# Attention stream of a decoder layer: the order of scores and weighted sums on TensorE

### What is the reference?

```python
s = einsum(q, k) * scale - slope * dist              # scores
p = masked_softmax(s, mask)                          # exp, divided by its sum
o = einsum(p, v)                                     # weighted sum
return gb[0] * o_c + gb[1] * o_s + gb[2] * o_w       # c: compressed, s: selected, w: window
```

### What does the change do?

In the loop over the groups, TensorE is given the scores of group i+2 and then the weighted sum of group i; before, it was given the scores of group i+1 and then the weighted sum of group i. Two groups of scores are taken ahead of the loop in place of one. Buffers and semaphore waits stay as they are.

```diff
                         gen, done, total = None, 0, 1
                         score(0)
+                        score(1)
                         for i, e in enumerate(stream):
-                            if i + 1 < N_E:
-                                score(i + 1)
+                            if i + 2 < N_E:
+                                score(i + 2)
                             weighted(i)
                             if e.kind != "W":
                                 continue
```

### Where does the old version spend its time?

The page is one execution under the profiler, slowest core; times in us unless marked ns, Lnnn a source line. Parts: engine busy times, 40 slices in busy tenths (PEclk is TensorE's granted clock), DMA queues, the critical chain, the costliest instruction groups (busy, mean ns, idle before and its releaser), DMA issues. The chain is left out here.

```text
span 2889.5 us, 55451 instructions; the slowest of 8 cores (2878.5 to 2889.5 us)
## 1 busy us (share of the span) xinstructions
PE 2260.8 (78%) x18666; PEld 1387.7 (48%) x18666; DVE 1235.8 (43%) x2892; ACT 1385.2 (48%) x2216; POOL 473.9 (16%) x561
## 2 busy tenths in 40 slices
PE   1566666667957778888877777348999999999998
PEld 0233333233434444444444444145776777677775
DVE  3444444533144554443332321133554555455554
ACT  0333343343145667777777778132433444344432
POOL 3100000000043332222222202400011100110011
PEclk9888888889579999999999999878999999999999
DMA  9821222202231111101010000395001100111000
GB/s 208 162 64 64 64 73 64 70 30 46 33 60 50 58 55 47 55 31 49 31 49 17 31 23 31 112 168 108 31 31 45 45 30 31 35 50 35 30 16 30
DMA packets 103257, 163.24 MB, mean 56 GB/s; under 512 B 23924, under 2 KB 73412, under 8 KB 102728
## 3 DMA queue, kind: packets, MB, share of 16 engines
q1 hardware_dynamic: 59752, 127.78, 13.8%
q0 software_dynamic: 43232, 31.92, 8.5%
HBM read 149.64 MB, written 41.94 MB: 66 GB/s over the span
## 5 line engine op out<-in xcount | busy, mean ns | idle before, releaser
L946 ACT ACTIVATE at_PT<-psum 128x1024 bf16<-128x1024 f32 (+1 forms) x760 | 726.5, 984 | 272.6 <-PE psum L977 128.1
L1306 ACT ACTIVATE ph_A<-psum,pv 128x256 f32<-128x256 f32 x352 | 167.2, 475 | 585.9 <-PE psum L1269 584.5
L1269 PE MATMUL psum<-ph_hT,ph_wg 128*128 128x258 bf16 x2816 | 375.5, 275 | 30.7 <-DMA ph_wu<-w_ffn_up 30.7
L605 PE MATMUL psum<-pj_hT,pj_wbuf 128*128 128x512 bf16 x1280 | 348.2, 431 | 58.6 <-DVE pj_qn L753 37.3
L1275 PE MATMUL psum<-ph_hT,ph_wu 128*128 128x256 bf16 x2816 | 370.1, 273 | 0.0
L970 PE MATMUL psum<-at_qa,w_ksT 128*128 128x512 bf16 (+3 forms) x1152 | 341.3, 372 | 0.0
L1000 PEld LDWEIGHTS psum<-w_vsa,at_PT 128*128 128x128 bf16 x4224 | 172.0, 98 | 317.6 <-issue 311.9
L1250 PE MATMUL psum<-ph_wd,ph_act 128*128 128x512 bf16 x1408 | 310.1, 382 | 12.7 <-DMA ph_wd<-w_ffn_down 10.3
L1000 PE MATMUL psum<-w_vsa,at_PT 128*128 128x65 bf16 x4224 | 223.5, 194 | 115.9 <-ACT at_PT L946 111.4
L1269 PEld LDWEIGHTS psum<-ph_hT,ph_wg 128*128 128x128 bf16 x2816 | 274.3, 98 | 74.9 <-issue 31.7
L1275 PEld LDWEIGHTS psum<-ph_hT,ph_wu 128*128 128x128 bf16 x2816 | 275.1, 98 | 39.7
(11 more groups left out here) (192 smaller groups left out, 2789.6 us busy)
## 6 DMA issues: line engine op xcount, KB each, us to landing
pj_xs<-x SPq DMA_DIRECT2D x32, 512.0 KB, 3.7
pj_wa<-w_ada SPq DMA_DIRECT2D x16, 1024.0 KB, 6.6
at_xr<-x SPq DMA_DIRECT2D x32, 512.0 KB, 3.6
out<-at_xr SPq DMA_DIRECT2D x32, 512.0 KB, 2.7
ph_x1t<-out SPq DMA_DIRECT2D x32, 512.0 KB, 3.5
out<-ph_x1t SPq DMA_DIRECT2D x32, 512.0 KB, 2.7
ph_wg<-w_ffn_gate POOLq DMA_DIRECT2D x4, 1408.0 KB, 47.4
ph_wu<-w_ffn_up POOLq DMA_DIRECT2D x4, 1408.0 KB, 56.0
```

Source lines behind the costliest of these rows:

```text
L605: m = E.matmul(out=pbank(p), lhsT=w[:, kc, c0:c0 + 128], rhs=hT[:, kc, :], start=(kc == 0), stop=(kc == 7))
L946: E.activation(out=PT[i % 3][:, 0:e.width], in_=psum[:, (i % 2) * 1024:(i % 2) * 1024 + e.width], func=AF.Exp).then_inc(s_exp, 1)
L1269: m = E.matmul(out=gate_b(k)[:, 0:TBF + 2], lhsT=wg[:, kc, c * 128:(c + 1) * 128], rhs=hT[:, kc, :], start=(kc == 0), stop=(kc == 7))
L1306: E.activation(out=A0[k % 2][:], in_=gate_b(k)[:, 0:TBF], func=AF.Identity, scale=fw(0, c)).then_inc(s_A, 1)
```

### How fast was the old version?

| | us |
|---|---|
| time, median of 3 runs | 2906.54 (2894.64 to 3060.74) |
| profiled execution, its own time | 2891.05 |
| its span | 2889.5 |
| PE busy | 2260.8 (78%) |
| ACT busy | 1385.2 (48%) |
| exponentials (L946), 760 | 726.5 busy, 984 ns each; 272.6 idle before them |
| weighted sums (L1000), 4224 with 65 columns | 223.5 busy, 194 ns each; 115.9 idle before them |

### What was predicted before the run?

It took a handover between PE and ACT in the attention groups as the bound: 105 us of waits go, 10 come back, so 2906.5 - 100 = about 2807 us, between 2765 and 2860, chance 0.83 of over 2% faster.

### What happened to the run time?

The edit saved 4.1% of the run time.

| | before | after |
|---|---|---|
| median, us | 2908.17 | 2788.55 |
| ratio, 95% interval | | 0.9592 [0.9551, 0.9633] |
| span of the profiled execution, us | 2889.5 | 2783.6 |
| first to last start of the 760 exponentials, us | 816.6 to 1814.6 = 998.0 | 822.9 to 1707.4 = 884.5 |
| PE busy in the attention stage, us | 776.5 of 1001 | 758.3 of 889 |

The kernel is 4.1% faster. Ratios use undisturbed executions alone, so a median over all runs, or a profiled execution such as before's quick one of 2891 us, can lie some us off them. The exponentials end up 113.5 us closer together; the stages on either side keep their length (attention begins 6 us later in the profile after, feed-forward takes 1 us more). So the whole gain lies in the attention stage. The clock did not rise.

The account below looks back on a forecast made before the run.

Parts of the forecast that it names:

- The stretch is bound by a handover, not by work: Attention groups, 880 to 1820 us: no engine is full; PE waits 131 us, in 307 waits, for exponentials before weighted sums.
- An exponential takes 1.06 us, and 0.84 us of TensorE's work stand behind it: One pair of attention groups: exponential 3.18 / 3 = 1.06 us, then weighted sum and two score matmuls, 0.84 us.
- 105 us, 80% of the 131 us of waits in the stretch from 880 to 1820 us, go: PE's waits for exponentials before weighted sums: scores come 0.24 us or more earlier, so about 105 of 131 us go.
- The waits behind VectorE's read of the compressed branch grow by 10 us, as the weighted sums come later: PE's 57 us of waits for this read stay; each of 26 may grow by a few tenths, 10 us back.
- Net 95 to 100 us, 2807 us: Whole kernel: 105 us gained less 10 us back, so 2906.5 - 100 = about 2807 us.
- VectorE's chain behind the heads sets the pace, 2855 us: Rival without speedup: branch-closing sums 0.6 us later at 128 head units add 77 us to the 57; about 2855 us.
- The exponentials then run nearly back to back: Attention stretch: with scores earlier, the exponentials, or else PE, should run nearly without gaps.

### Why was the prediction right, and where it was off?

Main cause, shown: before, TensorE did the weighted sum of a group (0.24 us) and often (in 192 of the 336 groups named below) an out-projection matmul (0.21 us) between the end of that group's exponential and the scores of the next group but one, which ScalarE needed for its next exponential but one. That closed a loop of 2.37 us for two groups in which ScalarE worked for two exponentials and stood for 0.43 us. With the scores first these 0.45 us leave the loop, two groups take 1.91 us, and ScalarE runs without gaps. In the 336 intervals between plain groups (two tiles of the selected branch, no mask) the pitch, from the start of one exponential to that of the next, went from 1.174 to 0.965 us, which is 70 of the stage's 113.5 us. The other 43 us lie outside these groups, and their cause is open. With the old order put back in these groups alone, the pitch was 1.177 us and the kernel took 2848 us; with the weighted sum alone put back ahead of the scores 1.090; with half of it 1.038; with the new order in these groups alone the kernel took 2823 us.

- *The stretch is bound by a handover, not by work.* Right. TensorE (PE) waited 138.7 us for exponentials in the stage before and 26.3 after, with the same matmuls and a clock of 0.96 and 0.95.
- *An exponential takes 1.06 us, and 0.84 us of TensorE's work stand behind it.* The 1.06 is misread: it is a third of a row of 3.18 us in which three exponentials are merged, neither the length of one (1.02 us) nor the least distance between two starts (0.92). The 0.84 us are read rightly but are not the whole round, which is 2.37 us with the out-projection matmul. The forecast time does not use either.
- *105 us, 80% of the 131 us of waits in the stretch from 880 to 1820 us, go.* Right: 112.4 us of the 138.7 in the whole stage went, 81%. That these waits go is the mechanism; the 80% had no row behind it, and that it came out so near is luck.
- *The waits behind VectorE's read of the compressed branch grow by 10 us, as the weighted sums come later.* Right: 63.9 to 73.9 us. With the new order in the 336 plain groups alone they stayed at 63.3, and with it in all others alone they were 73.9, so it is the others that lengthen them. Which late weighted sum does it is not shown.
- *Net 95 to 100 us, 2807 us.* The mechanism was right, the size somewhat too small; measured 2789, about 120 less by the medians and 106 between the two profiled executions. The term left out is PE's own busy time, which the sum held constant: it fell from 776.5 to 758.3 us for the same 8,933 matmuls. The stage's sum is then 112.4 and 18.1 less, 10.0 and 8.6 more (other waits), 112 in all. A busy span holds the end of the last matmul before a stop, and there were 197 fewer stops for exponentials (318 before, 121 after), 0.09 us for each; that it comes from these ends is argued from the rows, not shown. The Trainium skill, "TensorE: Matmul & The Clock Gate", "Single matmul latency", gives (398 + 512) / 2.4 = 379 ns for one matmul of 512 columns; the trace agrees, 0.38 us. Its section "Back-to-back issue gap" gives about 216 ns as the isolated gap from one to the next, and about 131 ns in a stream of weight loads and matmuls; here two score matmuls, each with its own weight load, start 0.21 us apart, as by the first figure. So up to 0.17 us of a matmul's record stands alone before a stop.
- *VectorE's chain behind the heads sets the pace, 2855 us.* It did not happen. Of the weighted sums' waits for VectorE only those for the compressed branch grew; those for its reads of the other branches were 4.1 us before and 3.7 after.
- *The exponentials then run nearly back to back.* Right in plain stretches, 0.965 us apart where 0.92 is the least seen. Of ScalarE's remaining idle time, 170 us, most ended with a mask's matmul, 104 us with a diagonal mask's, and 23 us with unmasked scores.

Open: the other 43 us. Sorted by the group whose exponential ends the interval, 24.5 us lie before the second groups of the heads, 11.7 before compressed groups, 4.3 before the first groups of the heads, 3.1 before the remaining plain groups, and nothing net before the third and fourth groups. Putting back the old order at the first groups of heads 1 and 2 lost 18.6 us, as TensorE's waits for VectorE's read of the compressed branch grew from 73.9 to 94.9 us; at those of heads 0 and 3 it lost 13.2 us without longer waits there. So scores done ahead of TensorE's waits for VectorE seem to have a part in it, but how much of the 43 us this is stays open, and whether the two losses add up was not tried.

### What carries over to other kernels?

In a loop over two engines with two buffers, add up the round trip from one buffer's release to its next use, and ask which work of the busy engine stands in it without need: what is not needed for the next handover goes behind it. The sign for it here was that both engines stood in turn for each other, with TensorE busy for 78% of the stage and ScalarE for 73%; the order alone, with no instruction made faster, gave 4.1%. After it, look for the waits that moved: here TensorE's waits for VectorE's reads of the compressed branch grew by 10 us.

### What did the runs show of the hardware?

Exponentials of 1.02 us start 0.92 us apart when their scores are ready (two in 1.94 us in the timeline of before): one begins before the former's record ends. So the least that a loop over them can take is their pitch, not their duration, and an engine without a gap in its records need not be the one that sets the pace: after, ScalarE's seven exponentials in 6.93 us have no gap, yet they start 0.985 us apart.

A wait at the start of a head can cost more than itself. After, in the profiled core (stretch, length, PE, PEld, DVE, ACT, POOL, clock):

```profile
1495.00:1501.50 6.50, 6.42 (x77) 4.27 (x76) 2.28 (x5) 6.14 (x7) 1.30 (x2) 1.00 0.01 4
1501.50:1505.60 4.10, 0.29 (x3) 0.00 (x0) 3.69 (x8) 1.44 (x2) 1.64 (x1) 0.86 0.00 0
1505.60:1508.00 2.40, 2.35 (x24) 1.88 (x25) 1.00 (x4) 0.64 (x1) 0.00 (x0) 0.50 0.00 0
```

```profile
1508.00:1510.50 2.50, 2.50 (x20) 1.40 (x19) 0.68 (x3) 1.32 (x3) 0.00 (x0) 0.50 0.00 0
```

The timeline of the same stretch:

```profile
1501.57 0.22 PE L977 MATMUL psum<-w_Ldiag,ident_bf 128*128 128x128 bf16 x1
...
1505.65 0.60 PE L1000 MATMUL psum<-w_vwa,at_PT 128*128 128x65 bf16 x8 [3.86 <-DVE at_acc L1089]
...
1506.36 0.31 PE L977 MATMUL psum<-w_Ldiag,ident_bf 128*128 128x128 bf16 x1
...
1507.87 1.06 PE L970 MATMUL psum<-at_qa,w_ksT 128*128 128x512 bf16 x2
```

TensorE stood 3.9 us for a read by VectorE. The granted clock was full before the stop and 0.50 (1.2 GHz) in the 4.9 us behind it: a mask matmul took 0.31 us there (0.22 before the wait), two scores 1.06 in place of 0.59. The shorter stage has as many of these waits (30, and 29 before), which may be why its mean clock is lower, 0.95 for 0.96; that is not shown.
